# Splitting the up weights in operations of 512 columns, with four buffers for their high halves

### Which function is being tuned?

```python
q = (xt @ peer_w_q).reshape(PEER_BLOCK, PEER_HEADS, 2, D_KEY_HALF)
s1, s2 = ...                                # scores against two sets of 128 keys
v1, i1 = lax.top_k(s1, 16); v2, i2 = lax.top_k(s2, 16)
...                                         # best 16 of the 256 sums, softmax -> gate, idx
act = gelu(einsum('thkd,td->thk', peer_u[idx], xt))
return einsum('thk,thkd->td', gate * act, peer_v[idx])
```

### What does the change do?

The high and low halves are made in operations of 512 columns instead of 256, so each expert has two copies and two subtractions instead of four and four. The high halves have four buffers of 512 columns instead of four of 256; the two additional ones lie in memory that is used by `Ys` later. TensorE waits for the low half twice per expert instead of four times. The ring of four raw buffers, its loads and their waits stay as they are.

```diff
-        hhiq = [at(f"hhiq{i}", [P, 256], hhi_at + 1024 * i, F32R) for i in range(4)]
+        hhi += [at(f"hhi{i}", [P, 512], BASE + 134464 + 2048 * (i - 2), F32R) for i in range(2, 4)]
...
             def lo(c, q):
                 pool.wait_ge(s_hhi2, c + 1)
-                cols_ = slice(256 * (q % 2), 256 * (q % 2) + 256)
-                nc.gpsimd.tensor_tensor(hlo[q // 2 % 4][:, cols_], hraw[q // 2 % 4][:, cols_], hhiq[q % 4][:].bitcast(F32),
-                                        ALU.subtract).then_inc(s_hlo2, 1)
+                nc.gpsimd.tensor_tensor(hlo[q % 4][:], hraw[q % 4][:], hhi[q % 4][:].bitcast(F32), ALU.subtract).then_inc(s_hlo2, 1)
...
             with pool.Fori(1, NI // RIT) as k:
-                for q in range(4 * RIT):
-                    lo(k * (4 * RIT) + q, q)
+                for q in range(2 * RIT):
+                    lo(k * (2 * RIT) + q, q)
...
-            def quarter(c, q, load):
-                if q % 2 == 0:
-                    act.wait_ge(s_hraw[q // 2 % 4], load)
-                if not isinstance(c, int) or c >= 4:
-                    act.wait_ge(s_up_mm, c - 3)
-                A(hhiq[q % 4][:], hraw[q // 2 % 4][:, 256 * (q % 2):256 * (q % 2) + 256], ACT.Copy).then_inc(s_hhi2, 1)
+            def half(q, load, k=0):
+                act.wait_ge(s_hraw[q % 4], load)
+                if not isinstance(k, int) or k or q >= 4:
+                    act.wait_ge(s_up_mm, k * 16 + (2 * q - 6))
+                A(hhi[q % 4][:], hraw[q % 4][:], ACT.Copy).then_inc(s_hhi2, 1)
...
                 for x in range(4):
-                    pe.wait_ge(s_hlo2, e * 4 + (x + 1))
+                    if x % 2 == 0:
+                        pe.wait_ge(s_hlo2, e * 2 + (x // 2 + 1))
...
-                        ins = three(PS[:, slot % 4, 0:TQ], hhiq[x][:, P * kk:P * kk + P], lo_[:, P * (k % 4):P * (k % 4) + P],
+                        ins = three(PS[:, slot % 4, 0:TQ], hi_[:, P * (k % 4):P * (k % 4) + P], lo_[:, P * (k % 4):P * (k % 4) + P],
```

More of the change, by code:

```diff
@@ L273, in build @@
         mid = Region(BASE + 134464, hole_at)
+        assert mid.pos == BASE + 134464
         Ys = mid.put("Ys", [P, D])
@@ L723, in _ @@
                 wlo_of(i)
-            for q in range(4):
-                lo(q, q)
-            for q in range(4, 4 * RIT):
+            for q in range(2 * RIT):
                 lo(q, q)
             with pool.Fori(1, NI // RIT) as k:
-                for q in range(4 * RIT):
-                    lo(k * (4 * RIT) + q, q)
+                for q in range(2 * RIT):
+                    lo(k * (2 * RIT) + q, q)
             def act_of(n):
@@ L1043, in _ @@
                     score((q - 3) // 2)
-            for c in range(4):
-                quarter(c, c, 16)
+            for q in range(2):
+                half(q, 16)
             score(PH - 1)
@@ L1075, in up_rest @@
                     if gate and e == 1:
-                        act.wait_ge(s_hhi2, 16 * k + 4)
-                    for x in range(4 if e or not gate and (not isinstance(k, int) or k) else 0):
-                        quarter(k * 16 + (4 * e + x), 4 * e + x, k * 32 + 16 * (e // 2 + 1))
+                        act.wait_ge(s_hhi2, 8 * k + 2)
+                    for x in range(2 if e or not gate and (not isinstance(k, int) or k) else 0):
+                        half(2 * e + x, k * 32 + 16 * (e // 2 + 1), k)
                     if blank:
@@ L1112, in _ @@
             for e in range(NI - RIT, NI):
-                for x in range(4):
-                    quarter(4 * e + x, (4 * e + x) % 16, 16 * (e // 2 + 1))
+                for x in range(2):
+                    half(2 * (e - NI + RIT) + x, 16 * (e // 2 + 1), NI // RIT - 1)
                 gelu(e - 1, e - 1, False)
@@ L1591, in up @@
                         pe.wait_ge(s_gelu, e - 3)
-                    lo_ = hlo[(2 * slot + x // 2) % 4]
+                    hi_, lo_ = hhi[(2 * slot + x // 2) % 4], hlo[(2 * slot + x // 2) % 4]
                     for kk in range(2):
                         k = 2 * x + kk
-                        ins = three(PS[:, slot % 4, 0:TQ], hhiq[x][:, P * kk:P * kk + P], lo_[:, P * (k % 4):P * (k % 4) + P],
+                        ins = three(PS[:, slot % 4, 0:TQ], hi_[:, P * (k % 4):P * (k % 4) + P], lo_[:, P * (k % 4):P * (k % 4) + P],
                                     H1h[:, k, :], H1l[:, k, :], k == 0, k == KT - 1)
@@ L2129, in _ @@
             tt(b3, b3, along(gsum[:], 16), ALU.subtract).then_inc(s_gexp, 1)
[L2130 to L2135, removed]
+            for q in range(2):
+                dve.wait_ge(s_hhi2, 8 * GATED + q)
+                dve.wait_ge(s_hraw[q], 32 * GATED + 16)
+                dve.wait_ge(s_up_mm, 16 * GATED + (2 * q - 6))
+                v.tensor_copy(hhi[q][:], hraw[q][:]).then_inc(s_hhi2, 1)
             dve.wait_ge(s_gate, 1)
```

### What did one profiled run look like?

One profiled execution on the slowest core, in us unless ns is written; L12 is line 12 of the kernel. 1 busy time (PEld: TensorE's weight loads), 2 busy tenths in 40 slices (PEclk: granted clock), 3 DMA queues, 4 the chain that ended last, 5 costly groups with the idle time before them and its releaser, 6 DMA issues.

```text
span 1316.7 us, 32800 instructions
## 1 busy us (share of the span) xinstructions
PE 1275.3 (97%) x11218; PEld 1210.3 (92%) x11218; DVE 978.2 (74%) x2116; ACT 647.5 (49%) x1454; POOL 708.9 (54%) x871
## 2 busy tenths in 40 slices
PE   8999999989999999999999999999999999999996
PEld 5977797879899999999999999999999999999995
DVE  6447778775599999578888888811587778777886
ACT  4656544322444566654444444455554444444443
POOL 6000011420554989876666666678666555555670
PEclk8999999999999999999999999999999999999998
DMA  4362220003341555554445444467498898888882
GB/s 144 119 167 63 72 80 3 3 3 121 112 145 37 143 152 145 153 152 127 127 126 127 126 127 126 128 200 208 134 299 286 274 287 275 276 283 272 278 304 73
DMA packets 113978, 206.73 MB, mean 157 GB/s; under 512 B 30394, under 2 KB 31946, under 8 KB 113706
## 3 DMA queue, kind: packets, MB, share of 16 engines
q1 hardware_dynamic: 83178, 167.83, 42.1%
q0 software_dynamic: 12288, 33.60, 7.7%
q10 hardware_dynamic: 18432, 4.20, 1.5%
HBM read 198.38 MB, written 7.17 MB: 156 GB/s over the span
## 4 chain that ended last, share of the span: by engine, by line
PE 80%; POOL 7%; DVE 5%; issue 4%; ACT 2%; DMA 1%; POOLq 0%; SPq 0%; DVEq 0%; ACTq 0%
PE PS L1167 21%; PE PS L1169 21%; PE PS L1168 21%; POOL hlo L706 6%; PE PS L1604 4%; PE PS L1263 1%; POOL vr L744 1%; PE PS L1447 1%; PE PS L1449 1%; PE PS L1432 1%; PE PS L1174 1%; PE PS L1162 1%; DMA wraw<-in_wbig 1%; DVE wlo L1689 1%; DVE XF L1689 0%
## 5 line engine op out<-in xcount | busy, mean ns | idle before, releaser
L706 POOL TENSOR_TENSOR hlo<-hraw,hhiq 128x256 fp32r<-128x256 f32 x512 | 393.8, 780 | 136.0 <-ACT hhiq L788 132.6
L1167 PE MATMUL PS<-H1h,hhiq 128*128 128x320 f32 x1024 | 338.6, 331 | 4.6 <-POOL hlo L706 4.2
L788 ACT ACTIVATE hhiq<-hraw 128x256 fp32r<-128x256 f32 x508 | 210.8, 418 | 235.3 <-PE PS L1169 185.7
L1169 PE MATMUL PS<-H1h,hlo 128*128 128x320 f32 x1024 | 315.7, 308 | 0.0
L1168 PE MATMUL PS<-H1l,hhiq 128*128 128x320 f32 x1024 | 315.4, 308 | 0.0
L1167 PE MATMUL PS<-Wh,vhi 128*128 128x256 f32 x1024 | 289.2, 282 | 1.1 <-DVE Wl L1689 1.1
L1169 PE MATMUL PS<-Wh,vlo 128*128 128x256 f32 x1024 | 287.9, 281 | 0.0
L1168 PE MATMUL PS<-Wl,vhi 128*128 128x256 f32 x1024 | 287.7, 281 | 0.0
L1167 PEld LDWEIGHTS PS<-H1h,hhiq 128*128 128x128 f32 x1024 | 193.3, 189 | 9.8 <-POOL hlo L706 5.7
L744 POOL DMA_INDIRECT vr<-in_vE,vix x128 | 139.8, 1093 | 113.1 <-DVE Ys L2217 85.2
L1167 PEld LDWEIGHTS PS<-Wh,vhi 128*128 128x128 f32 x1024 | 193.8, 189 | 1.9 <-DVE Wl L1689 1.7
(11 more groups left out here) (352 smaller groups left out, 2235.9 us busy)
## 6 DMA issues: line engine op xcount, KB each, us to landing
hraw<-in_uT SPq DMA_DIRECT2D x256, 256.0 KB, 2.7
vraw<-in_vE SPq DMA_DIRECT2D x128, 512.0 KB, 4.4
wraw<-in_wbig SPq DMA_DIRECT2D x50, 512.0 KB, 3.7
gsc<-gd ACTq DMA_DIRECT2D x128, 32.0 KB, 2.6
vr<-in_vE,vix POOLq DMA_INDIRECT x128, 5.1
xin<-in_xT SPq DMA_DIRECT2D x4, 336.0 KB, 3.9
out_yT<-XF SPq DMA_DIRECT2D x8, 160.0 KB
ckx<-in_ckT SPq DMA_DIRECT2D x2, 512.0 KB, 8.0
```

The lines of the kernel that those rows point to most:

```text
L706: nc.gpsimd.tensor_tensor(hlo[q // 2 % 4][:, cols_], hraw[q // 2 % 4][:, cols_], hhiq[q % 4][:].bitcast(F32), ALU.subtract).then_inc(s_hlo ...
L788: return nc.scalar.activation(out, in_, f, **kw)
L1167: mm(out, whi_, xhi, start=start, stop=False)
L1169: return mm(out, wlo_, xhi, start=False, stop=stop)
```

### How long did it take before?

| | before |
|---|---|
| time, median of 3 runs | 1320.34 us (1318.03 to 1320.76) |
| profiled execution: its time, its span | 1318.53 us, 1316.7 us |
| granted TensorE clock, mean | 0.994 of full speed |
| TensorE matmuls, busy | 1275.3 us (97%) |
| VectorE / ScalarE / GpSimd, busy | 978.2 / 647.5 / 708.9 us |
| up stage, first to last low-half matmul | 416.7 to 931.6 us |
| GpSimd's low-half subtractions (512) | 393.8 us busy, 136.0 us idle before them |

### What did the forecast say?

TensorE was taken to pace the up stage where nothing delays it, with raw-buffer slack deciding the effect. +2 us under routing, +1 us in the last 20 experts and a first block 0.6 us later gave about +3 us: 1323.5 us, range 1315 to 1332.

### Faster or slower?

New time over old: 1.0155, so slower.

| | before | after |
|---|---|---|
| time, median of 6 runs each, side by side | 1322.16 us (1318.03 to 1324.22) | 1342.93 us (1337.17 to 1346.55) |
| ratio, 95% interval | | 1.0155 (1.0135 to 1.0176) |
| span of the profiled execution | 1316.7 us | 1342.4 us |
| up stage, first to last low-half matmul | 416.67 to 931.63: 514.96 us | 421.50 to 957.32: 535.82 us |

The kernel became 1.55% slower, about 20.8 us. The up stage grew by 20.9 us, all of it; from its end to the end of the span both traces have 385.1 us. (The profiled execution after also enters the stage 4.8 us later. About 4 us of that arise before 165 us, where the change does nothing; the granted clock of the stretches 90 to 105 us and 150 to 165 us was 0.77 and 0.89 there, against 1.00 in both before.

What follows compares the result with a forecast made beforehand.

Steps and rivals of the forecast that it cites:

- in its parts without one-hot products: Up stage, first 44 and last 20 experts: the only parts where the change was said to act; together about +3 us.
- alone moves nothing: Up stage: GpSimd and ScalarE get less work, but neither was full, so this by itself was given no effect on time.
- The other term: Raw buffers in the up stage: slack falls from 1.1 us to 0.1 to 0.3 us; +2 us under routing, +1 us last 20.
- 0.6 us for the first product: Start of the up stage: the first block is ready some 0.6 us later.
- The strongest way to the other side: Up stage under routing: larger operations and deeper ring absorb stalls, most of 7 us return, 1314 us; faster had chance 0.23.
- the routing's stalls: From 440 to 560 us: GpSimd subtractions of 0.74 us took up to 2.42 us while VectorE routed; about 5% lost.
- the 7 us that could be won: Up stage, 416 to 560 us: 78 blocks at 1.85 us instead of 1.76 us lose some 7 us, the most winnable.

### Why was the prediction wrong?

The measured time, 1342.93 us, is 20.8 us above the kernel before; 1323.5 us was forecast, with a range up to 1332. The direction was right, but for a mechanism that explains only a fifth of the loss; that the main loss has the same sign is luck.

**The step that failed.** The forecast said that the change acts "in its parts without one-hot products" and that less work for GpSimd and ScalarE "alone moves nothing". The 64 experts with one-hot products were left out of the sum, and they hold 16.9 of the 20.9 us by which the up stage grew. The reasoning counted GpSimd's busy time, which fell as forecast (subtractions from 393.8 to 348.6 us), and not the time for which one of its operations shuts out VectorE. It used the exclusion from one side only: it named a subtraction of 0.74 us that took up to 2.42 us while VectorE did the routing, and didn't ask what a longer subtraction does to VectorE.

**The main cause.** For each of the 64 experts VectorE makes eight one-hot matrices, which TensorE multiplies in pairs. GpSimd's subtraction over 512 columns lasts 1.29 us instead of 0.74 us, and a one-hot that meets it waits until it ends: 1.31 us for an operation that takes 0.27 us by itself. Two one-hots per expert were stopped before and after; with the longer subtraction, all one-hots of an expert together took 1.99 us longer than undisturbed ones instead of 1.01 us. VectorE had 0.63 us of idle time per expert to give; by these figures 0.98 - 0.63 = 0.35 us were left to show, and 0.28 us did (4.655 against 4.373 us per expert). VectorE had no idle time any more, and an expert's first one-hot product started 0.05 us after its one-hots were ready, where it had 1.51 us in hand. With the subtraction alone cut back into two pieces of 256 columns, and all else of the change kept, the 64 experts took 281.6 instead of 296.6 us (279.7 before the change). With VectorE's other work cut instead (it weighs 16 of the 128 row groups of the gate matrix), and the long subtraction kept, they took 280.7 us. With only the larger set of buffers the whole kernel took 1318.62 us against 1321.66 us for the kernel before. So the length of the subtraction, through VectorE, is shown to be the cause of these 16.9 us.

The Trainium skill has this on the page "SBUF — State Buffer", section "Who interferes with whom": a VectorE operation in a two-port mode, which `tensor_scalar` can enter, and a GpSimd operation exclude each other for a whole instruction, and whichever comes second fully blocks. The trace agrees in that stopped one-hots end 0.08 to 0.09 us after the subtraction; it doesn't show their mode. The same section says that a VectorE operation with at most one input in SBUF, outside those modes, does not contend; in the trace before, the multiplications of PSUM by `W` kept their 0.41 and 0.68 us beside a subtraction.

**The risk could have been read from the trace before, its size only in part.** The one-hot groups had means of 398 and 449 ns, while undisturbed ones took 0.27 and 0.33 us; the extra time came in single operations of 0.77 us that ended with a subtraction of 0.74 us. VectorE's idle time ahead of them was 46.7 us over 64 experts, 0.73 us per expert, or 0.61 us counting only the 38.8 us that TensorE ended. If still two one-hots per expert are stopped, an excess of 1.0 us doubles, and against such a reserve that is a loss of 0.3 to 0.4 us per expert, some 17 to 25 us in all. If one is stopped, since the subtractions are half as many, the excess stays and nothing is lost. The trace before doesn't say which; the case with two would have been a rival worth a chance.

**The part that was right.** The other term, a ring of raw buffers with little slack left once a whole block must be copied and subtracted before its first product, was forecast at +2 us for the experts under routing and +1 us for the last 20; +2.0 and +1.9 us were measured. (With 0.6 us for the first product the terms add up to 3.6 us, where the forecast says about 3.) In the last 20 experts the median time from a finished low half to the weight load of the first product behind it fell from 0.82 to 0.23 us for an expert's first block, where 0.1 to 0.3 us was forecast; TensorE lost 1.2 us there ahead of the first products of blocks, where it had lost nothing. In the first 44 experts the size is a balance of which the forecast named one side: TensorE's delays at the start of a block (beyond the usual 0.147 us between products) grew from 5.5 to 9.7 us, while those in the middle of a block, 2.6 us before, went away, since no wait stands there any more. The low half delayed again, by two subtractions of 256 columns one behind the other (1.43 us for both), took another 2.0 us in the last 20 experts and 4.7 us in the first 44. The longer copy and subtraction also delayed the stage's first product: it started 1.09 us after the product ahead of it, against 0.34 us before; 0.6 us was forecast for that.

**The strongest way to the other side.** It was that the larger operations and the deeper ring would absorb the routing's stalls, for 1314 us. They didn't, as the forecast argued: with the operations of 512 columns that stretch grew by 2.0 us, and with the deeper ring of high halves alone, at 256 columns, it was 1.8 us shorter, of the 7 us that could be won (one trace each).

### What carries over to other kernels?

Before making a GpSimd operation longer, look at what VectorE does beside it: a VectorE operation that a GpSimd operation stops, as the one-hots here, waits until that ends, so fewer and longer operations can cost VectorE more even as GpSimd's busy time falls. The mean of a group that lies well above its undisturbed duration is the sign, and the idle time of that engine per period is the reserve; compare the two also in stretches where the engine changed by the diff isn't the bottleneck. And a larger block in a ring costs slack as a whole block (load, copy and subtraction one after the other), even when each engine gets less to do.

### What had not been expected of the hardware

- GpSimd's busy share doesn't tell how many one-hots are stopped (those of over 500 ns). There were 2.00 per expert both for four subtractions of 0.74 us and for two of 1.29 us, 1.02 for the same two when VectorE had less to weigh, 1.42 for the same 512 columns in two back-to-back pieces, and 1.00 for four subtractions with the larger set of buffers alone, where VectorE's busy time fell from 51.58 to 45.53 us of 60. That it hangs on how the two streams fall into step would fit these counts; no run varied that by itself.
- While VectorE routes, the exclusion works the other way: between 440 and 560 us the subtraction of 256 columns took up to 2.42 us before, and that of 512 columns up to 2.93 us after. Both began beside two operations of VectorE (`TENSOR_TENSOR` of `hit`), as the timelines of these two engines show, before and then after:

```profile
509.14 2.42 POOL L706 TENSOR_TENSOR hlo<-hraw,hhiq 128x256 fp32r<-128x256 f32 x1 [0.17 <-ACT hhiq L788]
509.15 1.82 DVE L1689 TENSOR_TENSOR hit<-iota,posf 128x768 f32<-128x768 f32 x2
```

```profile
517.94 1.80 DVE L1685 TENSOR_TENSOR hit<-hit,ixf 128x768 f32<-128x768 f32 x2
517.95 2.93 POOL L706 TENSOR_TENSOR hlo<-hraw,hhi 128x512 fp32r<-128x512 f32 x1
```

They ended 0.59 and 1.14 us after the second of these, and took 1.68 and 1.64 us longer than undisturbed subtractions (0.74 and 1.29 us). So a stopped subtraction waits, too, and here for two VectorE operations in a row.
